# Pooling branch as one stage: the projection written channel by channel, with tokens as the moving side

**Profiler page.** How to read it: one execution, slowest core, us unless ns; L and a number is a source line. 1 busy time by engine, 2 the same in 40 slices (tenths; PEclk the granted TensorE clock), 3 DMA queues, 4 the chain that set the end, 5 groups by cost and what they waited for, 6 DMA issues and landing times. The chain is left out here.

```text
span 2002.4 us, 26734 instructions
## 1 busy us (share of the span) xinstructions
PE 1799.7 (90%) x9784; PEld 1542.1 (77%) x9784; DVE 1032.5 (52%) x1907; ACT 842.9 (42%) x1699; POOL 198.9 (10%) x356
## 2 busy tenths in 40 slices
PE   5998869788899979589789997999999999999996
PEld 4897756587677757378568876999989999989996
DVE  3542548576788865454343425544445444464444
ACT  4320434366677753231254524433334433344443
POOL 0000521143343310010000000000000000000000
PEclk8999879878999989889889997999999999999998
DMA  5721443100000012240103102333334333343431
GB/s 173 232 101 41 131 126 108 40 1 1 1 1 1 1 42 96 96 173 1 63 1 132 58 22 100 117 124 130 130 123 162 111 127 130 131 170 130 163 130 65
DMA packets 111097, 184.56 MB, mean 92 GB/s; under 512 B 19248, under 2 KB 80112, under 8 KB 110919
## 3 DMA queue, kind: packets, MB, share of 16 engines
q1 hardware_dynamic: 99743, 158.50, 23.3%
q0 software_dynamic: 7408, 23.43, 3.4%
q10 hardware_dynamic: 3840, 1.23, 0.3%
HBM read 174.64 MB, written 12.73 MB: 94 GB/s over the span
## 5 line engine op out<-in xcount | busy, mean ns | idle before, releaser
L2525 DVE TENSOR_TENSOR mlp_dn_lo<-top_w_out_raw,mlp_dn_hi 128x1024 fp32r<-128x1024 f32 x96 | 117.6, 1225 | 299.1 <-ACT mlp_dn_hi L2448 299.1
L2365 PE MATMUL mlp_psU<-mlp_xT_hi,mlp_up_hi 128*128 128x384 f32 (+1 forms) x768 | 253.9, 331 | 5.3 <-DVE mlp_up_lo L2519 5.3
L2365 PE MATMUL mlp_psU<-mlp_xT_lo,mlp_up_hi 128*128 128x384 f32 (+1 forms) x768 | 252.2, 328 | 0.0
L2365 PE MATMUL mlp_psU<-mlp_xT_hi,mlp_up_lo 128*128 128x384 f32 (+1 forms) x768 | 252.1, 328 | 0.0
L2448 ACT CAST mlp_dn_hi<-top_w_out_raw 128x1024 fp32r<-128x1024 f32 x96 | 100.6, 1048 | 267.5 <-PE mlp_acc L2387 187.4
L2387 PE MATMUL mlp_acc<-mlp_dn_hi,mlp_h_hi 128*128 128x512 f32 x512 | 199.4, 389 | 0.0
L2387 PE MATMUL mlp_acc<-mlp_dn_hi,mlp_h_lo 128*128 128x512 f32 x512 | 199.2, 389 | 0.0
L2387 PE MATMUL mlp_acc<-mlp_dn_lo,mlp_h_hi 128*128 128x512 f32 x512 | 199.2, 389 | 0.0
L2365 PEld LDWEIGHTS mlp_psU<-mlp_xT_hi,mlp_up_hi 128*128 128x128 f32 x768 | 145.1, 189 | 9.4 <-issue 3.3
L2365 PEld LDWEIGHTS mlp_psU<-mlp_xT_lo,mlp_up_hi 128*128 128x128 f32 x768 | 145.1, 189 | 3.1
L2365 PEld LDWEIGHTS mlp_psU<-mlp_xT_hi,mlp_up_lo 128*128 128x128 f32 x768 | 145.1, 189 | 0.0
(11 more groups left out here) (407 smaller groups left out, 3953.2 us busy)
## 6 DMA issues: line engine op xcount, KB each, us to landing
top_w_out_raw<-in_w_up SPq DMA_DIRECT2D x48, 1024.0 KB
top_w_out_raw<-in_w_down SPq DMA_DIRECT2D x48, 1024.0 KB
cross_mem<-in_cache_mem_kv SPq DMA_DIRECT2D x8, 1024.0 KB, 5.0
qkv_w_raw<-in_w_in SPq DMA_DIRECT2D x8, 652.0 KB, 6.7
mem_w_raw<-in_w_mkv SPq DMA_DIRECT2D x8, 512.0 KB, 4.7
cmpin_raw<-in_cache_cmp_kv SPq DMA_DIRECT2D x32, 128.0 KB, 2.8
smp_sel<-in_cache_sel_kv SPq DMA_DIRECT2D x32, 128.0 KB
smp_sel<-in_cache_sel_kv POOLq DMA_DIRECT2D x32, 128.0 KB, 2.6
```

Of the source, the lines that this page charges most:

```text
L2365: m = nc.tensor.matmul(psU[n % 2][:, 0:w], a[:, u % 2, c, :], b[:, g % 2, c, 0:w], start=(c == 0 and n_pass == 0), stop=(c == KC - 1 and n ...
L2525: nc.vector.tensor_tensor(dn_lo[:, u % 2], dn_raw[:, k, a, :], dn_hi[:, u % 2].bitcast(F32), ALU.subtract).then_inc(s_dl, 1)
```

**Timings so far.**

| stretch, us | what happens there |
|---|---|
| 737.79 to 738.22 | last VectorE instruction of attention |
| 739.05 | first load of the pooling input is issued |
| 746.40 | first transpose of x |
| 750.81 to 811.5 | products of the pooling input, the first tile paced by the slices of w_in |
| 762.00 to 811.50 | TensorE busy 49.48 of 49.5 us, granted clock 1.00 |
| 811.51 to 812.20 | last copy of the pooling input |
| 819.71 to 828.4 | transposes back to channels |
| 828.4 to 849.6 | running sums and differences |
| 849.61 to 854.8 | mixing of the last group, copies |
| 854.82 | first instruction of the output projection's stage |
| 863.52 | its first product |

**Task.**

```python
def rms_norm(x, g):
    xf = x.astype(jnp.float32)
    y = xf * lax.rsqrt(jnp.mean(xf * xf, axis=-1, keepdims=True) + EPS)
    return (y * g.astype(jnp.float32)).astype(x.dtype)
...
POOL_WINDOWS = (2, 4, 8, 16)      # 4 groups of 128 channels, POOL_HIST = 15
...
pool_in = (rms_norm(x, g_norm1) @ w_in)[..., -512:]
pool_ext = concat([history (15 rows; zeros for the prompt), pool_in])
...
def pool_mix(ext, pos_base, w_pool):
    # running mean of the last w rows, w by group, minus the row itself
    ...
        means.append((hi[:, :, c] - lo) / cnt)
    d = (jnp.concatenate(means, axis=-1) - xf[:, POOL_HIST:]).astype(ext.dtype)
    d = d.reshape(B, T, N_POOL_GROUPS, POOL_CH)
    return jnp.einsum('btgc,gcd->btgd', d, w_pool).reshape(B, T, POOL_W)
...
mix = concat([rms_norm(attention, g_attn_out), rms_norm(m, pool_scale)])
x = x + mix @ w_out
```

**Change tried.**

`project` plus `pool_mix` become one stage, `pool_branch`. The weights of w_in are now the stationary side, 128 channels of a group at a time, and tokens move past them in blocks of 256, 384 and 448 columns, so the result has channels on its partitions and goes from PSUM straight into the extended rows; the transposes back are gone. The transposed x of all tokens is kept, four x tiles are in flight instead of two, and the four groups' first blocks are multiplied slice by slice as w_in arrives. The widest window (group 3) comes first; the averages of a group start when its last block is written. The differences are written where mT will be, and the mixing overwrites them. The newest rows, which are outputs, are gathered and transposed back in one small step, and stored by SyncE; the wait for these stores stands in the next stage. The loads of w_out start inside the stage, when x tiles have left the space that they share.

```diff
+def pool_branch(nc, t, ident, x_of, mT, y_new, w_raw, s_w, s_pool, p_pool, s_st):
...
+        xT_hi = ph.sb("xT_hi", [P, KC, TOK], F32R)
+        xT_lo = ph.sb("xT_lo", [P, KC, TOK], F32R)
...
+        x_t = w_raw[:, KC - XS:KC, :]
+        blocks = [(0, 2 * P), (2 * P, 5 * P), (5 * P, TOK)]
         cols = [(0, 512), (512, 1024), (1024, TOK)]
+
+        groups = [3, 2, 1, 0]
+        units = [(g, 0) for g in groups] + [(3, 1), (2, 1), (3, 2), (2, 2), (1, 1), (1, 2), (0, 1), (0, 2)]
...
             def _(sp):
-                sp.dma_start(state[:, :], t["state_pool"][0].rearrange("b s c -> (b s) c")).then_inc(s_c, 16)
-                sp.dma_start(w[:, :, :], t["w_pool"][0].rearrange("g c d -> c g d")).then_inc(s_c, 16)
-                sp.dma_start(edge[:, :, :], t["k_edge"]).then_inc(s_c, 16)
+                for i in range(2):
+                    sp.dma_start(x_t[:, i, :], x_of(i)).then_inc(s_x1[i], 16)
                 for c in range(KC):
+                    if c >= WS:
+                        sp.wait_ge(s_lo, c - WS + 1)
+                    sp.dma_start(slots[:, c % WS, :], t["w_in"][0][c * P:(c + 1) * P, C_PI:C_END]).then_inc(s_wi[c % WS], 16)
+                sp.dma_start(s_pool[:, 0:HIST - DT, :], t["state_pool"][0, :, DT:HIST, :]).then_inc(s_st, 16)
+                for c in (0, 1, 2, 3, 5, 6, 7, 4):
+
+                    sp.wait_ge(s_tr, 12 if c < KC - XS else 18 if c == KC - XS else 2 * (c + 1))
                     sp.dma_start(w_raw[:, c, :], t["w_out"][0][c * P:(c + 1) * P, :]).then_inc(s_w[c], 16)
+                sp.wait_ge(s_new, 1)
+                sp.dma_start(p_pool, y_new[0:HIST, :]).then_inc(s_st, 16)
+                for b in range(DB):
+                    sp.dma_start(s_pool[b, HIST - DT:HIST, :], y_new[HIST + b * DT:HIST + b * DT + DT, :]
+                                 ).then_inc(s_st, 16)
...
+                def product(u, c):
+                    g, k = units[u]
+                    a, b = blocks[k]
+                    for n_pass, (ws, xs) in enumerate(((w_hi, xT_hi), (w_hi, xT_lo), (w_lo, xT_hi))):
+                        m = nc.tensor.matmul(acc[u % 4][:, 0:b - a], ws[:, c, g * P:(g + 1) * P], xs[:, c, a:b],
+                                             start=(c == 0 and n_pass == 0), stop=(c == KC - 1 and n_pass == 2))
+                    if c == KC - 1:
+                        m.then_inc(s_mm, 1)
+
+                def unit(g, k):
+                    u = units.index((g, k))
+                    pe.wait_ge(s_ext, u - 3)
+                    pe.wait_ge(s_tl, 10 if k == 1 else 18)
+                    for c in range(KC):
+                        product(u, c)
+
+                def mix(g):
+                    pe.wait_ge(s_d, groups.index(g) + 1)
+                    for k, (a, b) in enumerate(cols):
+                        n = 3 * groups.index(g) + k
+                        if n >= 2:
+                            pe.wait_ge(s_m, n - 1)
+                        nc.tensor.matmul(psM[n % 2][:, 0:b - a], w[:, g, :], mT[:, g, a:b],
+                                         start=True, stop=True).then_inc(s_mix, 1)
+
+                transposes(0)
+                transposes(1)
+                pe.wait_ge(s_tl, 4)
+                for c in range(KC):
+                    pe.wait_ge(s_lo, c + 1)
+                    for u in range(4):
+                        product(u, c)
+                    if c in (2, 4, 6):
+                        transposes(c // 2 + 1)
+                transposes(5)
+                unit(3, 1)
+                transposes(6)
+                unit(2, 1)
+                transposes(7)
+                transposes(8)
                 pe.wait_ge(s_c, 48)
-                for k in range(NT + 1):
-                    if k >= 2:
-                        pe.wait_ge(s_ext, k - 1)
-                    r = rows_of(k) if k < NT else DB * HIST
-                    for g in range(4):
-                        src = yp[0:r, k, g * P:(g + 1) * P] if k < NT else state[:, g * P:(g + 1) * P]
-                        m = nc.tensor.transpose(psT[k % 2][:, g, 0:r], src, ident[0:r, 0:r])
-                    m.then_inc(s_tr, 1)
+                pe.wait_ge(s_tl, 17)
                 for g in range(4):
+                    m = nc.tensor.transpose(psT[0][:, g, 0:n_old], state[:, g * P:(g + 1) * P], ident[0:n_old, 0:n_old])
+                m.then_inc(s_old, 1)
+                unit(3, 2)
+                unit(2, 2)
+                unit(1, 1)
+                unit(1, 2)
+                mix(3)
+                unit(0, 1)
+                mix(2)
+                unit(0, 2)
+                pe.wait_ge(s_ext, len(units))
+                for g in range(4):
+                    m = nc.tensor.transpose(psT[1][0:HIST + DB * DT, g, :], newest[:, g, :], ident[:, :])
+                m.then_inc(s_nt, 1)
+                mix(1)
+                mix(0)
 
             @block.scalar
             def _(act):
...
+                def weight_hi(c):
+                    if c == 0:
+                        act.wait_ge(s_g, 16)
+                    act.wait_ge(s_wi[c % WS], 16 * (c // WS + 1))
+                    nc.scalar.mul(w_hi[:, c, :], slots[:, c % WS, :], gT[:, c:c + 1]).then_inc(s_hi, 1)
+
+                def write(g, k):
+                    u = unit_no(g, k)
+                    a, b = blocks[k]
+                    act.wait_ge(s_mm, u)
+                    src = acc[(u - 1) % 4]
+                    if k < 2:
+                        nc.scalar.copy(ext[:, g, HIST + a:HIST + b], src[:, 0:b - a]).then_inc(s_ext, 1)
+                        return
+                    nc.scalar.copy(ext[:, g, HIST + a:HIST + SEQ], src[:, 0:SEQ - a])
+                    nc.scalar.copy(newest[:, g, :], src[:, SEQ - HIST - a:TOK - a])
+                    nc.scalar.copy(samples[:, g, :, HIST:seq_len], src[:, SEQ - a:TOK - a].rearrange("p (b s) -> p b s", b=DB)
+                                   ).then_inc(s_ext, 1)
...
+                square_sum(0)
+                square_sum(1)
+                weight_hi(0)
+                hi(0)
+                weight_hi(1)
+                hi(1)
+                weight_hi(2)
+                weight_hi(3)
+                square_sum(2)
+                weight_hi(4)
+                hi(2)
+                weight_hi(5)
+                square_sum(3)
+                weight_hi(6)
+                hi(3)
+                weight_hi(7)
+                square_sum(4)
+                hi(4)
+                square_sum(5)
+                for g in groups:
+                    write(g, 0)
+                hi(5)
+                square_sum(6)
+                hi(6)
+                square_sum(7)
+                write(3, 1)
+                square_sum(8)
+                hi(7)
+                hi(8)
+                write(2, 1)
...
+                write(3, 2)
+                write(2, 2)
+                write(1, 1)
+                write(1, 2)
+                write_mix(3)
+                write(0, 1)
+                write_mix(2)
+                write(0, 2)
...
+                write_mix(1)
+                write_mix(0)
...
+                def averages(g):
+                    dve.wait_ge(s_ext, unit_no(g, 2))
                     wide = 2 << g
                     cur, m, at = ext[:, g, :], 1, 1
                     while m < wide:
...
-def mix_out(nc, t, x_of, aT, mT, x, raw, s_w, s_next):
+def mix_out(nc, t, x_of, aT, mT, x, raw, s_w, s_next, s_pool_stored):
...
+                sp.wait_ge(s_pool_stored, 16 * (DB + 2))
...
-            project(nc, "pin", all_tiles, x_of, t["g_norm1"][0], t["w_in"][0][:, C_PI:C_END], PW, yp, store_pool, stored[1],
-                    t, ident)
-            pool_mix(nc, t, ident, yp, mT, w_out_raw, s_w_out)
+        y_new = mixed.sb("y_new", [HIST + DB * DT, PW], side="right")
+        pool_branch(nc, t, ident, x_of, mT, y_new, w_out_raw, s_w_out, o["s_pool"][0], o["p_pool"][0, 0], stored[1])
```

More of the change, by code:

```diff
@@ L349, in project @@
     return n_stores[0]
-def pool_mix(nc, t, ident, yp, mT, w_raw, s_w):
+def pool_branch(nc, t, ident, x_of, mT, y_new, w_raw, s_w, s_pool, p_pool, s_st):
     seq_len = HIST + DT
@@ L361, in pool_mix @@
     length = p_len + DB * seq_len
+    n_old = DB * HIST
+    XS, WS = 4, 4
     with ExitStack() as ctx:
-        ph = Phase(nc, ctx, "mix")
+        ph = Phase(nc, ctx, "pool")
+        work = ph.sb("work", [P, 2 * length])
+        w_hi = ph.sb("w_hi", [P, KC, PW], F32R)
+        w_lo = ph.sb("w_lo", [P, KC, PW], F32R)
+        xT_hi = ph.sb("xT_hi", [P, KC, TOK], F32R)
+        xT_lo = ph.sb("xT_lo", [P, KC, TOK], F32R)
+        junk = ph.sb("junk", [P, DM])
+        gT = ph.sb("gT", [P, KC])
+        stat = ph.sb("stat", [P, 4, NT])
@@ L364, in pool_mix @@
         ext = ph.sb("ext", [P, 4, length])
-        sums = ph.sb("sums", [P, 2, length])
-        diff = ph.sb("diff", [P, 4, TOK])
-        state = ph.sb("state", [DB * HIST, PW])
+        state = ph.sb("state", [n_old, PW])
         w = ph.sb("w", [P, 4, P])
```

(171 more changed lines are left out.)

**After the run.** Run time went down by 1.2%.

The new kernel takes 1981.16 us (median of 4, 1979.85 to 1988.42) against 2006.22 us before (median of 4, 2000.82 to 2007.16): a ratio of 0.9877, 95% interval 0.9856 to 0.9899, so 25 us less. The profiled execution took 1988.42 us; it reached the changed stage 7.75 us later than the profile of before, through code that is the same in both. The stages are therefore compared from their own first load to the first product of the output projection, which is 124.5 us before and 98.5 us after.

A forecast was written before the change was run, and what follows sets the result against it. The prediction took the projection as bound by TensorE, with 43.3 us of stages running one behind the other after it. Saving 34 us and giving back 8 made net 26 us: 1980 us, range 1970 to 1990.

The forecast's parts named there:

- the work behind the products: Between the projection's last product and the output projection: 43.3 us would become about 9, 34 us saved.
- given back: In the new stage: mixing between products (4 us), a slower opening and late transposes would together cost 8 us.
- the boundary: Change of stage behind the projection: its 8.2 us with TensorE idle would go outright.
- the transposes back: Behind the projection: 8.7 us of transposes would go outright, since products come out channel by channel.
- The averages of the narrowest window: Behind the last products: only this window's sum of 1.43 us and its difference stay exposed, about 3 us.
- The products with tokens moving: In the projection: 96 matmuls each of 256, 384 and 448 columns take about 50 us, no real gain.
- The case against: Opening starves on transfers and fixed engine order, TensorE at half clock through most products: 2015 us; chance of slower 0.03.
- w_out would arrive in time: At the output projection: w_out's loads still arrive in time; no size given.
- the rest would stay as it was: Outside the changed stage: the rest of the kernel keeps its order; no size given.

**Why the prediction was right.**

The forecast was 1980 us, range 1970 to 1990, and the kernel took 1981.16 us against 2006.22 before. The mechanism was right: averages that stood alone behind the products before now run beside them. That the sum came within 2 us is in part luck, as its steps missed both ways: the work behind the products shrank by 1.8 us more than forecast, and 1.7 us more were given back.

The main cause of the gain is that the work behind the products, the boundary, the transposes back, the averages and the last mixing, shrank from 43.3 to 7.5 us, and the largest part of that is the averages running beside products. With the new stage otherwise unchanged and the averages and mixing held back to its end, it took 112.3 us instead of 98.5, and the kernel 1994.85 instead of 1981.16 us. So the overlap is worth 13.9 us in the stage (from its first load to the first product of the output projection), more than half of the 26.0 us that the stage lost.

- *The work behind the products, the tail, was forecast at 9 instead of 43.3 us, 34 saved; measured 7.5, 35.8 saved.* The averages of the narrowest window, alone exposed, took 3.04 us, as forecast. What made the tail shorter than forecast was mostly the clock: the last mixing takes 2.23 us at a granted clock of 1.00 where it took 4.10 at 0.50 before, and TensorE now stands still for only 0.52 us ahead of it, where it was 3.85. With the order of the groups turned round, so that the widest window came last, TensorE stood still for 4.88 us there and the same mixing took 4.10 us again.
- *The change of stage behind the products (the boundary, 8.2 us) and the transposes back to channels (8.7 us) would go outright.* They did. But most of the boundary needed no merging of stages: in the kernel before, with only the wait for its stores put off and the wait for constants moved to the transposes that use them, the 8.2 us became 2.1 and the kernel took 1999.5 us, 0.9964 of before (95% interval 0.9952 to 0.9977). That alone is 6.5 us of stage time without merging, which the prediction credited to the merging without asking what the idle time waited for. The Trainium skill's page "DMA: Bandwidth & Descriptors", section "Anatomy of one DMA — SWDGE (gpsimd) path", puts the fixed cost of a transfer at about 2.0 us, most of it the confirmation of the write. That is for GpSimd's path. Here, before the change, a store was issued by SyncE 0.8 us behind the start of the last copy, and the next stage's first instruction came 2.6 us behind that issue, which fits such a cost with the barrier included; no run here shows the store's part alone.
- *The products with tokens moving would take about 50 us and gain nothing.* From start to start in the timeline they take 47.6 us at full clock, 50.2 with the part at half clock. Before, 216 matmuls at 0.233 us are 50.3 us, and 13 at half clock add 2.5, so they gained 2.6. The forecast took 58 ns off for 128 columns less, but the 331 ns that it used is a mean over matmuls of 384 and 320 columns; from start to start it is 53 to 59 ns (0.227 to 0.233 us for 512 columns, 0.174 for 384), so the size came out near all the same. Nor do the durations that it named add to 50 us: they overlap, and 96 each of 273, 331 and 360 ns are 92.5 us. Its 50 us agree with the distances between starts, which it did not give.
- *Eight us would be given back, by mixings between products, the opening, and transposes that wait.* It was 9.7: 2.9 in the opening and 6.8 in the stretch from the first product to the last. In that stretch 4.1 are the two mixings between products (measured by taking them out) and 3.2 are waits of TensorE, mostly for x tiles, 5.1 us in all against 1.9 before; the faster products take 2.6 off, and the other 2.1 were not followed up. The opening's 2.9 us were put down in the prediction to shared transfers and other engines' time; the trace has them as the second tile's transposes and parts, which the first product now waits for. The first transpose comes about 7.3 us behind the first load in both kernels, so the difference lies behind it. With the parts of both x tiles made ahead of the first slices of w_in, the first product came 0.54 us sooner and the kernel took 1980.83 us, no change.
- *The case against, a starved opening and half clock through most products, did not come about.* The granted clock was 0.83 over the first 18 us of products and 1.00 from there on. The 2015 us given for this case do not follow from its terms either: twice 50 us would add 50 to the forecast of 1980, so 2030.
- *w_out would arrive in time, and the rest would stay as it was.* The loads of w_out now go out 61.6 us ahead of their first product instead of 47.0, and the opening of the output projection took 8.8 against 8.7 us: the earlier loads bought nothing. The stretch from there to the MLP's first product varied from 355.5 to 358.6 us over the profiles of the six kernels here, and the kernel before (355.7) and its form with the waits moved (358.6) lie at its two ends, so this is no effect of the change.

The steps sum to 2.9 + 6.8 - 35.8 + 0.1 = -26.0 us in the stage, against 26 forecast, and 25 us in the medians. The stretches are each from one profiled execution of a kernel; how much of the gain is the clock's, other than in the last mixing, was not isolated.

**What to carry to other kernels.**

Where one engine works alone behind a stage that binds another, look for work units whose last input comes early: giving products out by channel group let three of four averages start under the remaining products, and taking the widest window first left 3.0 us exposed instead of 7.4. Before merging two stages, ask what each idle stretch at their boundary waits for; here two waits in the wrong place were 6.5 us and needed a few moved lines. An idle stretch of TensorE can also be paid in the work behind it: the last mixing, priced at 4.10 us in the old profile, took 2.23 us once the wait ahead of it was short.

**What the runs showed of the hardware.**

The clock made the same mixing cost about two prices, by what TensorE did before: 2.23 us at a granted clock of 1.00 behind 0.52 us of idling, 4.10 us at 0.50 behind 4.88 us of idling (with the widest window last) or 3.85 us (before). The idle time just ahead does not settle it alone: with the averages and mixings held back to the end, the second mixing took 3.80 us at 0.56 behind only 1.90 us of idling, where the mixing ahead of that had run at 0.50. The transposes back to channels behind 2.25 us of idling ran at 1.00 and took 7.4 us; behind 8.2 us of idling they ran at 0.72 and took 8.7. The Trainium skill's page "TensorE: Matmul & The Clock Gate", section "What's actually happening", says that the array runs at 1.2 GHz by default and that activity releases 2.4 GHz; the traces agree, with 0.50 and 1.00 as the two levels.

In the three-pass products a matmul with its own weight load took 0.119, 0.174 and 0.203 us start to start for 256, 384 and 448 moving columns at full clock: a block of 256 columns cost 0.465 ns for each column and one of 448 columns 0.453, so the narrow one was 2.6% dearer.
